# A float32 decoder step on one core: gate and up projections both by seven block products, own PSUM banks for the two groups, x updates ahead of weight splits

## The diff under test

MODES turns the up units of nine pairs into a second group of products ("SP" becomes "SS"). A gate group uses PSUM banks 0 to 3 and an up group banks 4 to 7, and TensorE's waits for free banks go by pair and side. In ScalarE's and VectorE's programs some steps change place: the high part of the next x tile goes ahead of its square, halves of activations are handed on a step later (the `late` list), and an x update of the down projection stands ahead of the weight splits of its event. The down pieces use the PSUM pairs in another order, and the mixers' first waits follow that.

```diff
--- before.py
+++ after.py
@@ -42,9 +42,9 @@
 UNIT = 8
 
 CHUNKS = ((0, 6), (6, 11))
-MODES = ("PP", "PP") + ("SP",) * 9
+MODES = ("PP", "PP") + ("SS",) * 9
 HEAD = 2
-DOWN_PAIRS = (2, 3, 1, 0, 2, 1, 0, 3)
+DOWN_PAIRS = (1, 0, 2, 3, 1, 0, 2, 3)
 DOWN_ORDER = [(0, 0), (1, 0), (0, 1), (1, 1)] + [(m, p) for m in range(2, 8) for p in range(2)]
 ORDER = ("P1", "P6", "P2", "P5", "P3", "P7", "P4")
 PRODUCTS = {"P1": ("a", 0), "P2": ("a", 1), "P3": ("d", 1), "P4": ("b", 0), "P5": ("c", 0), "P6": ("c", 1), "P7": ("d", 0)}
@@ -347,10 +347,9 @@
             w = slot_w(batch.slot, low)[:, 0:batch.tiles * P]
             return w if batch.kind == "unit" else w.rearrange("p (k n) -> p k n", n=P)
 
-        def banks_of(q):
-
-            p1, p6, p2, p5 = (1, 0, 3, 2) if q % 2 else (0, 1, 2, 3)
-            return {"P1": p1, "P6": p6, "P2": p2, "P5": p5, "P3": p6, "P7": p1, "P4": p2}
+        def bank_of(which, up):
+
+            return 4 * up + {"P1": 0, "P6": 1, "P2": 2, "P5": 3, "P3": 0, "P7": 1, "P4": 2}[which]
 
         def act_slot(n):
 
@@ -973,12 +972,11 @@
             def square(k, m, slot):
 
                 act.wait_ge(x_ready, KD * k + m + 1)
-                if not isinstance(m, int) or m >= 2 or k:
+                if k < LAST_NORM:
+                    act.activation(of_h(hb_h, m), two(xT[:, m, :]), ACT.Copy, scale=h_scale(k, m)).then_inc(h_hi, 1)
+                if m >= 2 or k:
                     act.wait_ge(ssum_added, KD * k + m - 1)
-                act.activation(tmp[:, slot, :], tile(xT, m), ACT.Square).then_inc(sq_ready, 1)
-                if k < LAST_NORM:
-                    act.activation(of_h(hb_h, m), two(tile(xT, m)), ACT.Copy, scale=prm[:, bass.ds(m + NORM_PRM[k], 1)])\
-                       .then_inc(h_hi, 1)
+                act.activation(tmp[:, slot, :], xT[:, m, :], ACT.Square).then_inc(sq_ready, 1)
 
             def norm(k):
 
@@ -1030,26 +1028,24 @@
                     own = BY_FIRST[f, g, "a"].n + (6 if MODES[t][1] == "P" else 4)
                     q = GROUPS * f + g
                     if which == "P1":
-                        if late:
-                            high(late.pop())
                         reach(done)
                         if q:
                             act.wait_ge(block_sum, BLOCK_SUMS * (q - 1) + C11_SUM)
-                        act.activation(snapT[:, 2, :], PS[:, banks_of(q)["P1"], 0:HALF], ACT.Copy).then_inc(p1_copied, 1)
+                        act.activation(snapT[:, 2, :], PS[:, bank_of("P1", up), 0:HALF], ACT.Copy).then_inc(p1_copied, 1)
                         ahead(done, own - 1)
                     elif which == "P2":
                         ahead(done, own)
+                        if late:
+                            half_of(*late.pop())
                     elif which == "P5":
                         ahead(done, own + 1)
                     elif which == "P3":
                         ahead(done, own + 2)
-                        half_of(2 * t, up)
                     elif which == "P7":
                         ahead(done, own + 3)
-                    elif which == "P4" and up:
-                        late.append(2 * t + 1)
+                        half_of(2 * t, up)
                     elif which == "P4":
-                        silu(2 * t + 1)
+                        late.append((2 * t + 1, up))
 
                 late, at = [], 0
                 for n_event, event in enumerate(EVENTS):
@@ -1057,19 +1053,27 @@
                     if event[0] == "unit" and event[1] < 2 * HEAD:
                         head(*event[1:], done)
                     elif event[0] == "unit":
-                        high(event[1])
+                        if late:
+                            half_of(*late.pop())
                         if event[1] % 2 == 0:
+                            high(event[1])
                             ahead(done, at + 10)
+                        else:
+                            late.append((event[1], 1))
                     elif event[0] == "prod":
                         at = BY_FIRST[f, event[1], "a"].n
                         group_step(*event[1:], done, late)
                     else:
                         _, c, m, p = event
                         if late:
-                            high(late.pop())
-                        ahead(done - 1)
-                        if c and p:
+                            half_of(*late.pop())
+                        if p == 0:
+                            ahead(done - 1)
+                        elif c:
                             square(s + 1, m, m % 2)
+                            ahead(done)
+                        else:
+                            ahead(done)
 
             chain = [0]
 
@@ -1683,6 +1687,10 @@
                 def head(n, up, done):
 
                     ahead(done - 1)
+                    if up:
+                        dve.wait_ge(t_act, X_TURNED + 2 * (KP * f + n) + 2)
+                        dve.tensor_tensor(ht_l[:, :, n, :], snapT[:], ht_h[:, :, n, :].bitcast(F32), ALU.subtract)\
+                           .then_inc(t_dve, 1)
                     reach(done)
                     if not up:
                         if n == 0:
...
@@ -1733,12 +1738,10 @@
 
                     q = GROUPS * f + g
                     own = BY_FIRST[f, g, "a"].n + (6 if MODES[t][1] == "P" else 4)
-                    bank = {w: PS[:, n, 0:HALF] for w, n in banks_of(q).items()}
+                    bank = {w: PS[:, bank_of(w, up), 0:HALF] for w in PRODUCTS}
                     u2, u3, p1 = (snapT[:, n, :] for n in range(3))
                     (c11, c12), (c21, c22) = ([tmp[:, a + 2 * up, h * HALF:(h + 1) * HALF] for h in range(2)] for a in range(2))
                     if which == "P1":
-                        if late:
-                            low(late.pop())
                         ahead(done, own - 1)
                     elif which == "P2":
                         reach(done)
@@ -1750,6 +1753,8 @@
                             dve.wait_ge(act_lo if up else prod_ready, base + 2 * t - 1)
                         add(q, C11_SUM, c11, p1, bank["P2"])
                         ahead(done, own)
+                        if late:
+                            low(late.pop())
                     elif which == "P5":
                         ahead(done, own + 1)
                     elif which == "P3":
@@ -1758,8 +1763,6 @@
                         add(q, C12_SUM, c12, c12, bank["P3"], V_SUM)
                         half_of(2 * t, up, q)
                         ahead(done, own + 2)
-                        if up:
-                            low(2 * t)
                     elif which == "P7":
                         reach(done)
                         add(q, U3_SUM, u3, u2, bank["P7"])
@@ -1771,6 +1774,7 @@
                         add(q, C21_SUM, c21, u3, bank["P4"])
                         half_of(2 * t + 1, up, q)
                         if up:
+                            low(2 * t)
                             late.append(2 * t + 1)
 
                 late, at = [], 0
@@ -1794,11 +1798,13 @@
                         _, c, m, p = event
                         if late:
                             low(late.pop())
-                        ahead(done - 1)
-                        if p:
+                        if p == 0:
+                            ahead(done - 1)
+                        else:
                             update_down(s, f, c, m, done)
                             if c:
                                 add_square(s + 1, m, m % 2)
+                            ahead(done)
 
             def update_down(s, f, c, m, done):
 
@@ -2541,13 +2547,31 @@
 
                 def up_place_free(n, c):
 
-                    older = [t for t in range(CHUNKS[c][0], n // 2) if MODES[t][1] == "P"]
-                    if older and older[-1] < HEAD:
+                    older = [t for t in range(CHUNKS[c][0], n // 2)]
+                    if older and older[-1] >= HEAD and MODES[older[-1]][1] == "S":
+                        g = next(e[1] for e in EVENTS if e[0] == "prod" and e[3:] == (older[-1], 1))
+                        pe.wait_ge(block_sum, BLOCK_SUMS * (GROUPS * f + g + 1))
+                    elif older and older[-1] < HEAD:
                         pe.wait_ge(prod_ready if n % 2 else gate_read, base + 2 * HEAD)
                     elif older:
                         pe.wait_ge(prod_ready, base + 2 * older[-1] + n % 2 + 1)
                     else:
-                        pe.wait_ge(x_part, part + 2 * (8 if n % 2 else 5))
+                        pe.wait_ge(x_part, part + 2 * (8 if n % 2 else 7))
+
+                def groups_place_free(t, up):
+
+                    c = t >= CHUNKS[1][0]
+                    older = [u for u in range(CHUNKS[c][0], t) if u >= HEAD]
+                    if older and MODES[older[-1]][up] == "S":
+                        g = next(e[1] for e in EVENTS if e[0] == "prod" and e[3:] == (older[-1], up))
```

(44 more changed lines are left out.)

## The program it belongs to

```python
def half_ffn(x, g, w_gate, w_up, w_down):
    h = rmsnorm(x, g)
    return 0.5 * ((jax.nn.silu(h @ w_gate) * (h @ w_up)) @ w_down)
...
for layer in range(DEPTH):                      # 2
    x = x + half_ffn(x, ln_ffn[layer, 0], ...)
    x = x + mixer(rmsnorm(x, ...), ...)         # even: GLA and DeltaNet; odd: stick-breaking attention and RG-LRU
    x = x + half_ffn(x, ln_ffn[layer, 1], ...)
y = rmsnorm(x, ln_final)
```

## Where the time went without the edit

| | us |
|---|---|
| median of 3 runs (2201.98 to 2203.17) | 2202.05 |
| profiled execution, its own time | 2202.66 |
| its span in the trace | 2201.0 |
| TensorE (PE) busy | 2130.2 (97%) |
| VectorE (DVE) busy | 1355.8 (62%) |
| ScalarE (ACT) busy | 865.4 (39%) |

### One profiled run, no edit

How to read it: one execution, slowest core, us unless ns; L and a number is a source line. 1 busy time by engine, 2 the same in 40 slices (tenths; PEclk the granted TensorE clock), 3 DMA queues, 4 the chain that set the end, 5 groups by cost and what they waited for, 6 DMA issues and landing times.

```text
span 2201.0 us, 42242 instructions
## 1 busy us (share of the span) xinstructions
PE 2130.2 (97%) x17908; PEld 2069.0 (94%) x17908; DVE 1355.8 (62%) x2124; ACT 865.4 (39%) x1232; POOL 67.3 (3%) x140
## 2 busy tenths in 40 slices
PE   7999999999988999999999999999999999999998
PEld 7999999998877899999999999999997599999997
DVE  6763775686456557636756754775657646745754
ACT  5331333344244543313424332333357735322333
POOL 0000000100100000000000000000102300000000
PEclk9999999999988999999999999999999999999999
DMA  4232232533200333322323232332324423232321
GB/s 150 87 106 87 82 106 65 135 83 81 78 7 3 91 104 90 105 86 79 108 75 106 78 106 87 112 91 77 101 68 130 151 77 106 78 111 82 116 74 62
DMA packets 318363, 199.16 MB, mean 90 GB/s; under 512 B 10007, under 2 KB 313267, under 8 KB 318169
## 3 DMA queue, kind: packets, MB, share of 16 engines
q1 hardware_dynamic: 309840, 174.49, 27.0%
q0 software_dynamic: 6160, 19.84, 3.1%
q10 hardware_dynamic: 2176, 2.15, 0.3%
HBM read 188.52 MB, written 8.05 MB: 89 GB/s over the span
## 4 chain that ended last, share of the span: by engine, by line
PE 88%; DVE 7%; ACT 2%; issue 1%; DMA 1%; ACTq 0%; DVEq 0%; SPq 0%
PE PS L2499 62%; PE PS L2520 17%; PE PS L2657 4%; DVE wlo L1604 1%; PE PS L3199 1%; PE PS L3118 1%; PE PS L3132 0%; PE PS L3101 0%; DMA stage<-in_w_in_e 0%; DVE X L2046 0%; PE PS L2510 0%; ACT whi L960 0%; PE PS L3121 0%; PE PS L3184 0%; DVE xT L1810 0%
## 5 line engine op out<-in xcount | busy, mean ns | idle before, releaser
L2499 PE MATMUL PS<-hb_h,whi 128*128 128x260 f32 x2448 | 499.5, 285 | 9.3 <-DVE hb_l L1640 6.2
L2499 PE MATMUL PS<-hb_h,wlo 128*128 128x260 f32 x2448 | 495.5, 284 | 0.0
L2499 PE MATMUL PS<-hb_l,whi 128*128 128x260 f32 x2448 | 493.8, 283 | 0.0
L2499 PEld LDWEIGHTS PS<-hb_h,whi 128*128 128x128 f32 x2448 | 381.1, 189 | 13.0 <-DVE hb_l L1640 6.8
L2499 PEld LDWEIGHTS PS<-hb_h,wlo 128*128 128x128 f32 x2448 | 378.2, 189 | 0.0
L2499 PEld LDWEIGHTS PS<-hb_l,whi 128*128 128x128 f32 x2448 | 377.8, 189 | 0.0
L1604 DVE TENSOR_TENSOR wlo<-stage,whi 128x1024 fp32r<-128x1024 f32 (+1 forms) x193 | 232.3, 1203 | 118.7 <-ACT whi L960 115.2
L960 ACT ACTIVATE whi<-stage 128x1024 fp32r<-128x1024 f32 (+1 forms) x193 | 200.0, 1038 | 126.8 <-PE PS L2520 62.7
L1604 DVE TENSOR_TENSOR wlo<-stage_x,whi 128x1024 fp32r<-128x1024 f32 (+1 forms) x148 | 175.4, 1187 | 84.6 <-ACT whi L960 83.8
L2499 PE MATMUL PS<-act_l,whi 128*128 128x260 f32 x896 | 180.8, 283 | 0.0
L1807 DVE SCALAR_TENSOR_TENSOR tmp<-PS,rstd 128x520 f32<-128x520 f32 x64 | 44.6, 697 | 220.9 <-PE PS L2499 220.9
(11 more groups left out here) (472 smaller groups left out, 3828.0 us busy)
## 6 DMA issues: line engine op xcount, KB each, us to landing
stage<-in_ffn_w_up SPq DMA_DIRECT2D x88, 512.0 KB, 3.8
stage_x<-in_ffn_w_gate SPq DMA_DIRECT2D x36, 1024.0 KB, 5.1
stage<-in_w_in_e SPq DMA_DIRECT2D x28, 512.0 KB, 3.8
stage_x<-in_ffn_w_down SPq DMA_DIRECT2D x20, 512.0 KB, 4.2
stage<-in_ffn_w_down SPq DMA_DIRECT2D x40, 256.0 KB, 2.7
stage<-in_w_in_o SPq DMA_DIRECT2D x20, 512.0 KB, 3.8
stage<-in_ffn_w_gate SPq DMA_DIRECT2D x16, 512.0 KB, 3.8
stage_x<-in_ffn_w_down SPq DMA_DIRECT2D x20, 384.0 KB, 3.7
```

The lines of the kernel that those rows point to most:

```text
L2499: mm = pe.matmul(psum[:, half, :], w, x(k, half), start=first and w is hi and x is rhs_hi, stop=last and w is lo)
```

## Forecast, written ahead of the run

VectorE was predicted to replace TensorE as the bound in gate and up stretches: 36 pairs going from 21.6 to 24.4 us add 101 us, less 16 and 3, so 2202 becomes 2284 us, range 2232 to 2330.

## Measured

Run time went up by 2.6%.

| | before | after |
|---|---|---|
| median, us | 2202.61 (2201.98 to 2204.47, 4 runs) | 2260.89 (2260.21 to 2263.45, 4 runs) |
| ratio to before | | 1.0264 (95% interval 1.0251 to 1.0276) |
| span of the profiled execution, us | 2201.0 | 2258.4 |
| TensorE busy, us | 2130.2 | 2100.4 |
| VectorE busy, us | 1355.8 | 1598.9 |

The account below looks back on a forecast made before the run.

Parts of the forecast that it names:

- The work added to VectorE: In gate and up pairs: an extra split, sums of weight blocks and additions of products add 7.6 us, 16.1 to 23.7.
- The idle time of hand-overs: In each pair, ScalarE's hand-overs (high split, then low split) no longer hide in VectorE's idle time: 0.7 us, to 24.4.
- Sixteen us back from weights split ahead at the start of chunks: Eight chunks each begin with one group's weights already split during the down pieces, saving about 2 us each, 16 us.
- The new order and the own banks save at most 3 us: Reordered token sums and x updates, and own PSUM banks, shorten short waits by at most 3 us.
- The strongest way to the other side: VectorE keeps up by overlap and working off surplus in down pieces; TensorE's 52 us saving stands, 2150 us; faster: 0.06.

## Afterwards

### Why the prediction was right in direction and range, and which of its terms missed

The main cause of the measured outcome: the second group of seven products moves a pair of output tiles from TensorE's pace to VectorE's. Before, a pair took 21.60 us, all of it matmuls, with VectorE busy for 16.12. Now TensorE needs 20.16, but VectorE is busy for 22.72 of the 23.57 us that a pair takes. Two runs show the link, not only the coincidence: with the four sums of weight blocks cut narrow in the up groups, VectorE's work fell by 2.07 us a pair, the pair by the same 2.07, and the kernel from 2260.9 to 2185.9 us; cut in both groups, VectorE fell to 18.70 us, the pair to TensorE's 20.16, and the kernel to 2136.8. And with the new order and banks but the old plain up units it took 2199.3 us, so the rest of the change costs nothing net.

*The work added to VectorE: 7.6 us a pair, to 23.7.* Nearly right: busy time rose by 22.72 - 16.12 = 6.6 us. The count of instructions and their durations held. The mis-sized part is that the durations were added up as if the instructions did not overlap, which was too much by about 1 us: an addition of 0.42 us began at 280.81, and the next, which does not read its result, at 281.15, 0.34 us later; of two at 298.40 and 298.85 the second reads the first one's result, and they are 0.45 us apart. The trace of before had such overlap already: its groups of one pair add to 16.7 us for 16.12 busy. The Trainium skill, VectorE: DVE Perf Modes, section The TRN2 errata, states (N + 151)/0.96 ns for a float32 tensor_tensor addition of N elements. The trace agrees for single instructions: 693 ns for a sum of 512 elements against 691 by the formula, and 1,218 ns for a subtraction of 1,024 against 1,224.

*The idle time of hand-overs: 0.7 us a pair, to 24.4.* The size came out near, by luck: VectorE's gap is 0.85 us, but its stated cause, hand-overs from ScalarE, is not what fills it. None of it is put down to ScalarE, 0.2 us is a wait for TensorE, and the rest are short gaps between VectorE's own instructions. ScalarE itself got 1.6 us more a pair (8.41 to 10.05), not 3. The hand-overs do show where the second group was added without the new order: there VectorE stood idle for 2.6 us a pair. The two terms together put a pair at 24.4 us, and it takes 23.57. 36 x 0.83 = 30 us is more than the whole miss from 2284 to 2261; the next term took 7 us of it back.

*Sixteen us back from weights split ahead at the start of chunks.* The mechanism shows in the second chunks, whose first fifteen products ran at full pace: five pairs took 114.4 us, where 5 x 23.57 would be 117.9, so about 3.4 us came back in each of the four. The first chunks do not begin behind down pieces, as the forecast had it, but behind the two plain pairs, and about 2 us came back in each. That makes 21 us. Only 9 of them show: from the chain of waits, the stretches of groups in all four stages add to 846 us after and 784 before, 62 more, where 36 x 1.97 would be 71. The other 12 us went into a cost that the forecast did not have: in eight places, five of them whole pairs, the granted clock was lower and the stretch 1.5 us longer (a pair at 0.93 took 25.10 us).

*The new order and the own banks save at most 3 us.* This step failed. The two were judged in the kernel as it was: there, with the up side still two plain units, they save 3.5 us, outside the pairs. With the second group they matter much more: that group with the old order and shared banks took 2302.1 us, 25.47 us a pair, since VectorE, now the bound, waited 2.6 us a pair, mostly for a copy and a high part that ScalarE made too late. With the new order but shared banks the kernel took 2266.0, and the own banks took about another 5 us off. For the second group without the two, the forecast's own sum gives 2287 us, 15 too low, since it put the idle time of hand-overs at 0.7 us a pair and there were 2.6. Too little idle time, and too little credit for the order that takes it away, largely cancelled. That is luck.

*The strongest way to the other side (VectorE keeps up, 2150 us).* It didn't happen: instructions overlap by 1 us a pair more than reckoned, but from 23.7 us to TensorE's 20.16 it would have taken 3.5. Its size was of the right order: with all four sums cut narrow in both groups, which brought VectorE's work under TensorE's, the kernel took 2136.8 us. The head start from the down pieces reached for fifteen products, about two groups; that the slots for split weights set this limit is argued from the program and not shown by a run.

By the Trainium skill, Perfetto Trace Analysis, section Identifying Performance Opportunities, the most-contended engine is to be optimized first, and it can change over the regimes of a kernel. The trace agrees: TensorE has 93% of the span and VectorE 71%, yet in the 23.57 us of a pair it is VectorE that has 96% and sets the pace.

### What to carry to other kernels

A product scheme that trades multiplications for additions is paid by another engine: add up that engine's busy time over one period of the stage, not over the kernel, and compare it with the new, shorter time of the engine relieved. Here 16.1 us of 21.6 looked like room, and 6.6 more against 20.16 was too much. When an engine becomes the bound, every hand-over that used to hide in its idle time starts to count, so that a new order of steps with own banks, worth 3.5 us in one kernel, was worth 41 in the other, about 36 of them by the order alone.

### What the hardware did that was not expected

The granted clock fell, from the higher to the lower of its two levels (2.4 and 1.2 GHz), in stretches where TensorE had gaps. Before the change the pairs ran back to back and kept 1.00 once the first group of a stage was through. In the changed kernel most pairs kept 1.00, with 168 matmuls in 23.57 us, but five of 36 had a mean of 0.93 and took 25.10 us, and the last matmuls of three chunks 1.5 us more; no wait of TensorE for weights was longer than 2.3 us there. With a sixth of a pair's matmuls taken out of the changed kernel, and such waits of up to 3.6 us, the mean in one pair was 0.86: the 140 matmuls were busy for 20.4 us, about as long as 168 had been (20.7), and the pair took 24.55 us, 1.0 more. So less work on an engine with gaps bought no shorter pair. Gaps alone do not decide it: with shared banks a pair took 23.90 us, with gaps too, and no pair's clock fell behind the first group of a stage. Why some pairs are hit and others not is open.
